# A state scan on VectorE whose second rotation is given to GpSimd

## The chip, the cores and the metric

One core of one Trainium2 chip. The metric is the device time of one execution in microseconds, of which the median of several runs is given. The engines are named TensorE (PE, with its weight loads as PEld), VectorE (DVE), ScalarE (ACT), GpSimd (POOL) and SyncE (SP, which only issues transfers here).

## The reference, cut to what matters

Two transformer-like blocks run one after the other on 512 positions of width 1024. The first block starts with a state-space mixer (S5), then a gated FFN, forgetting attention and a second FFN; the second block has two kinds of attention. Only the S5 mixer is touched. It has 64 groups of 16 channels; each group drives 64 complex states through a diagonal recurrence along time:

```python
bu_re = jnp.einsum('blgc,gpc->blgp', u_c, bb_re)
bu_im = jnp.einsum('blgc,gpc->blgp', u_c, bb_im)
...
_, _, hs_re, hs_im = lax.associative_scan(combine, (a_re, a_im, bu_re, bu_im), axis=1)
y = jnp.einsum('blgp,gcp->blgc', hs_re, cr) - jnp.einsum('blgp,gcp->blgc', hs_im, ci)
...
y = y + d_skip.astype(f32) * u.astype(f32)
y = jax.nn.gelu(y)
y = y * jax.nn.sigmoid(y @ w_glu.astype(f32))
return (y @ w_out.astype(f32)).astype(h.dtype)
```

The multiplier of the recurrence is complex, lambda = r e^(i theta). The kernel takes the angle out: it rotates the input back by theta k, scans real and imaginary parts each with a real coefficient, and rotates the scanned values forward again.

## The kernel before, in words

The program is written by hand, engine by engine, with semaphores between the engines; each engine runs its own list in the order in which it stands. Projections run in weight chunks of up to 128 x 2048, split into a rounded part (w_hi, ScalarE, L862) and a remainder (w_lo, VectorE, L1303), and TensorE makes three products of each (L461 to L463).

The S5 mixer has these stages. The input projection (s5_in) leaves u, which SP saves to DRAM (save_u, L356; the fourth save, u_saved[3], reads the buffer hn) and loads back in another layout as U (load_u, L361, eight transfers for each of eight tiles). VectorE meanwhile makes the table rot, the cosines and sines of theta k for 128 steps k (L1662 to L1684). Then comes the scan itself, eight tiles m of four state pairs each; four time positions are folded into a step, so a scan has 128 steps:

- TensorE multiplies U by Bm into two PSUM banks (from_input, L682, L691) and counts x_done. It also makes the direct term with Mt (L695).
- VectorE (loop at L1688): t1 and t2 are the products of the PSUM input with cosine and sine (L1697, L1698), a sum and a difference follow (L1700, L1701), then eight scans of 128 steps into t2 (L1704), with a single column of coef as the multiplier. The second rotation is two products of the scanned t2 with cosine and sine (L1709, L1710) and a difference and a sum (L1711, L1712) into X, which has two buffers. The last one counts x_ready.
- TensorE multiplies X by CL (from_states, L698, L703), and counts y_done.
- ScalarE copies the result out of PSUM (y_tile, L1098), SP writes it to DRAM and reads it back in the layout of a projection's input (L389 to L398), ScalarE applies gelu and rounds (gelu_tile, L1104), VectorE makes the remainders xn_lo (L1718), and TensorE starts the projection s5_glu.

GpSimd has little to do: two memsets (Bz and Mt), and the loads of adaw, the weights of the modulation, which VectorE consumes from s5_glu on. The first two of these are issued when rot is ready (L446), the others each when VectorE has used one (L451).

In one iteration of VectorE's loop everything stands in one queue:

```python
dve.wait_ge(x_done, m + 1)
if m:
    dve.wait_ge(x_ready, m)
TT(t1[:], b_in, c_k, ALU.mult)
```

The functions that the change touches, and what calls them:

Of the kernel before, what the change touches and what calls it, by code (L numbers as in the profile page):

```python
# [16 lines left out]
ALU = mybir.AluOpType  # L17
# [3 lines left out]
P = 128  # L21
S = 512
D = 1024
DT = D // P
# [9 lines left out]
NCK = S // TC  # L34
# [59 lines left out]
def row(t, m):  # L94

    return t[:, m] if isinstance(m, int) else t[:, bass.ds(m, 1)].rearrange("p o n -> p (o n)")
# [6 lines left out]
def build(nc, weights, ada_w, ada_k, cT, xT, c, params, consts, rope, s5p, s5bc, s5d, fox_f, out):  # L103
    with ExitStack() as ctx:
        build_in(ctx, nc, weights, ada_w, ada_k, cT, xT, c, params, consts, rope, s5p, s5bc, s5d, fox_f, out)
# [8 lines left out]
def build_in(ctx, nc, weights, ada_w, ada_k, cT, xT, c, params, consts, rope, s5p, s5bc, s5d, fox_f, out):  # L114
    place = [16512]

    def sb(name, shape, dt=F32):
        t = nc.alloc_sbuf_tensor_at(name, shape, dt, offset=place[0])
        place[0] += (int(np.prod(shape[1:])) * mybir.dt.size(dt) + 31) // 32 * 32
        return t  # L120

    def sem(name):
        return ctx.enter_context(nc.semaphore(name))
# [3 lines left out]
    xn_at = place[0]  # L127
# [14 lines left out]
    sq_at = place[0]  # L142
    sq = sb("sq", [P, 2, S])
    nt_at = place[0]
    nt, hn = sb("nt", [P, 2, S]), sb("hn", [P, 2, S])
    stat = sb("stat", [P, 4, 4])
    coef = sb("coef", [P, GP])
# [5 lines left out]
    def put(name, address, shape, dt=F32):  # L153
        assert address + int(np.prod(shape[1:])) * 4 <= 229344, (name, arena)
        return nc.alloc_sbuf_tensor_at(name, shape, dt, offset=address)

    def at(name, kib, shape, dt=F32):
        return put(name, arena + int(kib * 1024), shape, dt)
# [14 lines left out]
    rot = at("rot", 44, [P, 2, GP, NCK])  # L173
    rtmp = put("rtmp", ada_at, [P, 2, GP, 32])
    U = put("U", xn_at, [P, GP, NCK])
    t1, t2 = put("t1", xn_at + 16384, [P, 2, 4, NCK]), put("t2", xn_at + 20480, [P, 2, 4, NCK])
    X = put("X", xn_at + 24576, [P, 2, 2, 4, NCK])
    yT = rot[:, 0].rearrange("p (m g) k -> p m (g k)", g=4)
    g32 = rot[:, 1].rearrange("p (m g) k -> p m (g k)", g=4)
# [54 lines left out]
    cl_step, rot_ready, kt_sum = sem("cl_step"), sem("rot_ready"), sem("kt_sum")  # L234
    turned, turned_out, kt_done, kt_out, mt_in = sem("turned"), sem("turned_out"), sem("kt_done"), sem("kt_out"), sem("mt_in")
    u_saved, u_in, x_done, x_used, x_ready = [sem(f"u_saved{n}") for n in range(4)], [sem(f"u_in{m}") for m in range(DT)], sem("x_done"), sem("x_used"), sem("x_ready")
    y_done, y_out, y_saved, y_in = sem("y_done"), sem("y_out"), [sem(f"y_saved{b}") for b in range(2)], [sem(f"y_in{m}") for m in range(DT)]
    ada0_in = [sem(f"ada0_in{g}") for g in range(8)]
    g_done, gh_done, gl_done = sem("g_done"), sem("gh_done"), sem("gl_done")
# [197 lines left out]
    @block.gpsimd  # L437
    def _(pool):
        nc.gpsimd.memset(Bz[:], 0.0).then_inc(bz_clear, 1)
        pool.wait_ge(kt_done, 1)  # L440
        nc.gpsimd.memset(Mt[:], 0.0).then_inc(mt_clear, 1)
        pool.wait_ge(mt_in, 256)
        pool.dma_start(cvec[:], c.to_broadcast([P, D])).then_inc(in_c, 16)
        pool.wait_ge(rot_ready, 1)
        for b in range(2):
            pool.dma_start(adaw[:, b], ada_w[b]).then_inc(ada_in[b], 16)  # L446
        with pool.Fori(1, 40) as i:
            for b in range(2):

                pool.wait_ge(ada_used, i * 2 + (b + 15))  # L450
                pool.dma_start(adaw[:, b], row(ada_w.rearrange("n p k -> p n k"), i * 2 + b)).then_inc(ada_in[b], 16)  # L451
        pool.wait_ge(ada_used, 96)
        pool.dma_start(ropt[64:P, :], rope).then_inc(in_rope, 16)
# [841 lines left out]
    def _(dve):  # L1295
        V = nc.vector
        modf = mod[:].rearrange("p a t -> p (a t)")

        def split(j, b, words=2048):

            dve.wait_ge(split_hi, j * 2 + (b + 1))
            dve.wait_ge(done[b], done_value(j, -1))
            V.tensor_tensor(w_lo[:, b, 0:words], raw[:, b, 0:words], f32(w_hi[:, b, 0:words]), ALU.subtract).then_inc(split_lo, 1)  # L1303
# [241 lines left out]
        def link(ins):  # L1545
            steps[0] += 1
            ins.then_inc(s5_step, 1)
            dve.wait_ge(s5_step, steps[0])
# [3 lines left out]
        TT, TS, STT = V.tensor_tensor, V.tensor_scalar, V.scalar_tensor_tensor  # L1552
# [135 lines left out]
        for m in range(DT):  # L1688
            b_in = ps[:, m % 2 * 2:m % 2 * 2 + 2].rearrange("p r (g k) -> p r g k", g=4)
            c_k, s_k = (rot[:, i:i + 1, 4 * m:4 * m + 4].to_broadcast([P, 2, 4, NCK]) for i in range(2))  # L1690
            x = X[:, m % 2]
            if m == 1:
                split(2, 0)
            dve.wait_ge(x_done, m + 1)
            if m:
                dve.wait_ge(x_ready, m)
            TT(t1[:], b_in, c_k, ALU.mult)  # L1697
            TT(t2[:], b_in[:, ::-1], s_k, ALU.mult).then_inc(x_used, 1)  # L1698
            dve.wait_ge(x_used, m + 1)
            TT(t1[:, 0], t1[:, 0], t2[:, 0], ALU.add)  # L1700
            link(TT(t1[:, 1], t1[:, 1], t2[:, 1], ALU.subtract))  # L1701
            for ri in range(2):
                for g in range(4):
                    ins = V.tensor_tensor_scan(t2[:, ri, g], coef[:, 4 * m + g:4 * m + g + 1].to_broadcast([P, NCK]), t1[:, ri, g],  # L1704
                                               0.0, ALU.mult, ALU.add)
            link(ins)
            if m >= 2:
                dve.wait_ge(y_done, m - 1)
            TT(t1[:], t2[:], c_k, ALU.mult)  # L1709
            link(TT(x, t2[:, ::-1], s_k, ALU.mult))  # L1710
            TT(x[:, 0], t1[:, 0], x[:, 0], ALU.subtract)  # L1711
            TT(x[:, 1], t1[:, 1], x[:, 1], ALU.add).then_inc(x_ready, 1)  # L1712
        dve.wait_ge(x_ready, DT)
        for m in range(DT):
            dve.wait_ge(gh_done, m + 1)
# [202 lines left out]
        for n in range(18):  # L1918
            following = FIRST["osb_0"] + n // 4
            mla_period(n, later=(lambda: split_next(following)) if n % 4 == 1 else None)  # L1920
            if n and n % 4 == 0:
                m = n // 4 - 1
# [124 lines left out]
```

## Time and profile before

| | |
|---|---|
| Median of three runs | 1855.69 us (1853.98 to 1858.59) |
| Profiled execution, its own time | 1857.77 us |
| Its span, first to last instruction | 1856.1 us |
| Busy: TensorE, VectorE, ScalarE, GpSimd | 91%, 58%, 39%, 3% of the span |
| Mean granted clock of TensorE | 0.962 of full speed |

The times in the trace count from the span's start. A row of the order of time gives start, duration, engine, line, operation, output and inputs with their shape, how many instructions were merged, and in brackets how long the engine had been idle before and what released it. L12 is line 12 of the kernel before. Names lose their numbers: t1 and t2 are both "t".

### The profile page before, as it was taken

The page shows a single profiled execution, that of the slowest core. Times are in us where ns is not written, and L with a number is a line of the kernel's source. Part 1 is how long each engine was busy: PE and PEld are TensorE (multiplying, and loading weights), DVE is VectorE, ACT ScalarE, POOL GpSimd, SP SyncE. Part 2 cuts the span into 40 slices and gives each one's busy share as a digit, 9 for nine tenths or more (in the row PEclk, how much of TensorE's full clock was granted, in tenths as well). Part 3 has the DMA queues.
Part 4 walks back from the last instruction along what each step waited for, and adds up shares of the span by engine and source line. Part 5 has one row for each costly group of instructions (what it writes and reads, how often), then busy time and mean ns, then how long its engine had stood idle before and what let it go on. Part 6 is the DMA issues. An engine that isn't in the chain of part 4 may idle for free.

```text
span 1856.1 us, 23571 instructions
## 1 busy us (share of the span) xinstructions
PE 1696.0 (91%) x8816; PEld 1347.3 (73%) x8816; DVE 1084.2 (58%) x1653; ACT 715.8 (39%) x1090; POOL 47.2 (3%) x88
## 2 busy tenths in 40 slices
PE   6965797999999989999988999999989999888996
PEld 4764676888888767777667888888777777665785
DVE  6899667566556664545445554345664563646443
ACT  4511323332233333444434332233445764545331
POOL 0000010000000000000000000000000000000000
PEclk9988898999999989999998999999989999999998
DMA  7342465343444453334112222332222221211231
GB/s 285 114 114 87 129 210 190 119 152 130 164 144 142 130 175 128 128 120 136 60 49 82 97 79 87 105 108 70 94 91 69 69 69 49 71 52 58 65 106 46
DMA packets 54588, 202.85 MB, mean 109 GB/s; under 512 B 9440, under 2 KB 18016, under 8 KB 40944
## 3 DMA queue, kind: packets, MB, share of 16 engines
q1 hardware_dynamic: 42800, 159.21, 25.5%
q0 software_dynamic: 11712, 42.60, 6.8%
q8 instruction: 50, 0.82, 0.2%
q14 instruction: 26, 0.21, 0.0%
HBM read 194.81 MB, written 6.32 MB: 108 GB/s over the span
## 4 chain that ended last, share of the span: by engine, by line
PE 73%; DVE 11%; issue 6%; ACT 5%; DMA 4%; SPq 0%; DVEq 0%; ACTq 0%; POOLq 0%
PE ps L461 22%; PE ps L462 21%; PE ps L463 21%; DMA adaw<-in_ada_w 3%; ACT w_hi L862 3%; DVE w_lo L1303 2%; PE ps L552 2%; PE ps L561 2%; PE ps L573 2%; DVE t L1704 1%; PE ps L612 1%; ACT pw L965 1%; DMA h<-in_xT 1%; DVE t L1709 1%; DVE t L1697 1%
## 5 line engine op out<-in xcount | busy, mean ns | idle before, releaser
L461 PE MATMUL ps<-xn_hi,w_lo 128*128 128x512 f32 x1264 | 512.1, 405 | 25.7 <-DVE xn_lo L1434 10.3
L462 PE MATMUL ps<-xn_lo,w_hi 128*128 128x512 f32 x1264 | 499.0, 395 | 0.0
L463 PE MATMUL ps<-xn_hi,w_hi 128*128 128x512 f32 x1264 | 499.0, 395 | 0.0
L1303 DVE TENSOR_TENSOR w_lo<-raw,w_hi 128x2048 fp32r<-128x2048 f32 (+1 forms) x145 | 311.8, 2150 | 227.8 <-ACT w_hi L862 227.6
L862 ACT ACTIVATE w_hi<-raw 128x2048 fp32r<-128x2048 f32 (+1 forms) x145 | 260.1, 1794 | 135.2 <-PE ps L463 133.4
L461 PEld LDWEIGHTS ps<-xn_hi,w_lo 128*128 128x128 f32 x1264 | 241.7, 191 | 84.2 <-issue 20.4
L463 PEld LDWEIGHTS ps<-xn_hi,w_hi 128*128 128x128 f32 x1264 | 241.1, 191 | 52.2
L462 PEld LDWEIGHTS ps<-xn_lo,w_hi 128*128 128x128 f32 x1264 | 242.1, 192 | 46.4
L461 PE MATMUL ps<-act_hi,w_lo 128*128 128x512 f32 x352 | 139.7, 397 | 2.2 <-DVE w_lo L1303 2.2
L463 PE MATMUL ps<-act_hi,w_hi 128*128 128x512 f32 x352 | 139.2, 396 | 0.0
L462 PE MATMUL ps<-act_lo,w_hi 128*128 128x512 f32 x352 | 139.2, 395 | 0.0
L894 ACT ACTIVATE sq<-h 128x512 f32<-128x512 f32 (+1 forms) x48 | 29.8, 629 | 154.9 <-DVE h L1386 108.7
L956 ACT ACTIVATE sq<-ps 128x128 f32<-128x128 f32 (+3 forms) x128 | 55.2, 431 | 73.3 <-PE ps L561 73.2
L1173 ACT ACTIVATE apad<-ps 128x512 f32<-128x512 f32 x44 | 26.4, 601 | 145.9 <-PE ps L463 144.2
L461 PEld LDWEIGHTS ps<-act_hi,w_lo 128*128 128x128 f32 x352 | 66.1, 188 | 20.2 <-issue 4.5
L1386 DVE SCALAR_TENSOR_TENSOR h<-ps,mod,h 128x512 f32<-128x512 f32 (+1 forms) x48 | 35.4, 749 | 75.2 <-PE ps L463 73.2
L1793 DVE TENSOR_SCALAR cv<-apad,par 128x512 f32<-128x512 f32 x44 | 23.9, 544 | 93.9 <-ACT apad L1173 93.9
L463 PEld LDWEIGHTS ps<-act_hi,w_hi 128*128 128x128 f32 x352 | 66.1, 188 | 16.0
L462 PEld LDWEIGHTS ps<-act_lo,w_hi 128*128 128x128 f32 x352 | 66.1, 188 | 15.7
L1180 ACT ACTIVATE act_hi<-prod 128x512 f32 x44 | 27.8, 632 | 124.3 <-DVE prod L1802 123.0
L1322 DVE CUSTOM_DVE_ANT_0 adaw<-adaw,cvec 128x1024 f32<-128x1024 f32 x44 | 53.6, 1219 | 33.0 <-DMA adaw<-in_ada_w 33.0
L561 PE MATMUL ps<-ident,pw 128*128 128x128 f32 x320 | 56.7, 275 | 17.1 <-ACT sq L956 15.8
(355 smaller groups left out, 2379.8 us busy)
## 6 DMA issues: line engine op xcount, KB each, us to landing
raw<-in_weights SPq DMA_DIRECT2D x97, 1024.0 KB, 4.9
adaw<-in_ada_w POOLq DMA_DIRECT2D x80, 512.0 KB, 4.9
raw<-in_weights SPq DMA_DIRECT2D x16, 768.0 KB, 4.3
raw<-in_weights SPq DMA_DIRECT2D x16, 640.0 KB, 3.9
ada<-in_ada_k SPq DMA_DIRECT2D x8, 1024.0 KB, 16.0
fbias<-f_dram SPq DMA_DIRECT2D x16, 256.0 KB, 3.6
raw<-in_weights SPq DMA_DIRECT2D x8, 512.0 KB, 3.6
h<-in_xT SPq DMA_DIRECT2D x1, 2048.0 KB, 12.7
```

Of the source, the lines that this page charges most:

```text
L461: pe.matmul(bank, lo_w, hi_x, start=start, stop=False)
L462: pe.matmul(bank, hi_w, lo_x, start=False, stop=False)
L463: return pe.matmul(bank, hi_w, hi_x, start=False, stop=stop)
L552: pe.matmul(ps[:, 4 + a, 0:(i + 1) * P], q(pair, a)[:, i * P:(i + 1) * P], k(pair, a)[:, 0:(i + 1) * P], start=True, stop=False)
L561: mm = pe.transpose(ps[:, 6, t * P:(t + 1) * P], pw[:, u % 4, t * P:(t + 1) * P], ident[:])
L573: mm = pe.matmul(ps[a * 64:a * 64 + 64, 7, i * P:(i + 1) * P], v[:, t, hd * 64:(hd + 1) * 64], pt[:, a, t * P:(t + 1) * P], start=t == 0, ...
L862: A(w_hi[:, b, 0:words], raw[:, b, 0:words], ACT.Copy).then_inc(split_hi, 1)
L894: A(sq[:, r], src, ACT.Square).then_inc(sq_ready, 1)
L956: A(pt[:, u % 2, 0:w], ps[:, 6, 0:w], ACT.Copy).then_inc(pt_done, 1)
L1303: V.tensor_tensor(w_lo[:, b, 0:words], raw[:, b, 0:words], f32(w_hi[:, b, 0:words]), ALU.subtract).then_inc(split_lo, 1)
L1322: V.tensor_tensor_reduce(w, w, cvec[:], 1.0, 0.0, ALU.mult, ALU.add, modf[:, q:q + 1]).then_inc(ada_used, 1)
L1386: ins = V.scalar_tensor_tensor(dst, src, col(mod[:, gate], m + 2 * DT), dst, ALU.mult, ALU.add)
```

## The change

GpSimd takes the second rotation. Behind its two early loads of adaw it waits for u_saved[3], then, for each tile, for scanned (VectorE's scans of that tile), its own last x_ready and, from the third tile on, y_done of the tile that used the same X buffer. It makes both products, waits for them (x_step), and makes the difference and the sum, of which the second counts x_ready. Its scratch t3 lies in hn. VectorE's scans go to two buffers, t2a and t2b, in turn, and from the third tile on its second product waits for the x_ready of the tile that had the buffer before. Line numbers after the change are 13 to 19 higher in this part.

```diff
-    t1, t2 = put("t1", xn_at + 16384, [P, 2, 4, NCK]), put("t2", xn_at + 20480, [P, 2, 4, NCK])
+    t1 = put("t1", xn_at + 16384, [P, 2, 4, NCK])
+    t2 = [put("t2a", xn_at + 20480, [P, 2, 4, NCK]), put("t2b", sq_at, [P, 2, 4, NCK])]
+    t3 = put("t3", nt_at + 4096, [P, 2, 4, NCK])
...
+    scanned, x_step = sem("scanned"), sem("x_step")
...
             pool.dma_start(adaw[:, b], ada_w[b]).then_inc(ada_in[b], 16)
+        pool.wait_ge(u_saved[3], 16)
+        for m in range(DT):
+            c_k, s_k = (rot[:, i:i + 1, 4 * m:4 * m + 4].to_broadcast([P, 2, 4, NCK]) for i in range(2))
+            x, tm = X[:, m % 2], t2[m % 2]
+            pool.wait_ge(scanned, m + 1)
+            if m:
+                pool.wait_ge(x_ready, m)
+            if m >= 2:
+                pool.wait_ge(y_done, m - 1)
+            nc.gpsimd.tensor_tensor(t3[:], tm[:], c_k, ALU.mult).then_inc(x_step, 1)
+            nc.gpsimd.tensor_tensor(x, tm[:, ::-1], s_k, ALU.mult).then_inc(x_step, 1)
+            pool.wait_ge(x_step, 2 * m + 2)
+            nc.gpsimd.tensor_tensor(x[:, 0], t3[:, 0], x[:, 0], ALU.subtract)
+            nc.gpsimd.tensor_tensor(x[:, 1], t3[:, 1], x[:, 1], ALU.add).then_inc(x_ready, 1)
         with pool.Fori(1, 40) as i:
...
-            x = X[:, m % 2]
+            tm = t2[m % 2]
             if m == 1:
                 split(2, 0)
             dve.wait_ge(x_done, m + 1)
             if m:
-                dve.wait_ge(x_ready, m)
+                dve.wait_ge(scanned, m)
             TT(t1[:], b_in, c_k, ALU.mult)
-            TT(t2[:], b_in[:, ::-1], s_k, ALU.mult).then_inc(x_used, 1)
+            if m >= 2:
+                dve.wait_ge(x_ready, m - 1)
+            TT(tm[:], b_in[:, ::-1], s_k, ALU.mult).then_inc(x_used, 1)
             dve.wait_ge(x_used, m + 1)
...
-                    ins = V.tensor_tensor_scan(t2[:, ri, g], coef[:, 4 * m + g:4 * m + g + 1].to_broadcast([P, NCK]), t1[:, ri, g],
+                    ins = V.tensor_tensor_scan(tm[:, ri, g], coef[:, 4 * m + g:4 * m + g + 1].to_broadcast([P, NCK]), t1[:, ri, g],
                                                0.0, ALU.mult, ALU.add)
-            link(ins)
-            if m >= 2:
-                dve.wait_ge(y_done, m - 1)
-            TT(t1[:], t2[:], c_k, ALU.mult)
-            link(TT(x, t2[:, ::-1], s_k, ALU.mult))
-            TT(x[:, 0], t1[:, 0], x[:, 0], ALU.subtract)
-            TT(x[:, 1], t1[:, 1], x[:, 1], ALU.add).then_inc(x_ready, 1)
+            ins.then_inc(scanned, 1)
         dve.wait_ge(x_ready, DT)
```

VectorE, the third tile of the scan, before the change (t_100 is t1, t_101 is t2, and the scans are listed as SCALAR_TENSOR_TENSOR):

```order
L1697 TENSOR_TENSOR t_100<-ps,rot 128x1024 [waits x_ready,x_done]
L1698 TENSOR_TENSOR t_101<-ps,rot 128x1024
L1700 TENSOR_TENSOR t_100<-t_100,t_101 128x512 [waits x_used]
L1701 TENSOR_TENSOR t_100<-t_100,t_101 128x512
L1704 SCALAR_TENSOR_TENSOR t_101<-coef,t_100 128x128 [waits s5_step]
L1704 SCALAR_TENSOR_TENSOR t_101<-coef,t_100 128x128 x7
L1709 TENSOR_TENSOR t_100<-t_101,rot 128x1024 [waits y_done,s5_step]
L1710 TENSOR_TENSOR X<-t_101,rot 128x1024
L1711 TENSOR_TENSOR X<-t_100,X 128x512 [waits s5_step]
L1712 TENSOR_TENSOR X<-t_100,X 128x512
```

The same tile on VectorE in the changed kernel:

```order
L1714 TENSOR_TENSOR t_100<-ps,rot 128x1024 [waits scanned,x_done]
L1717 TENSOR_TENSOR t2a<-ps,rot 128x1024 [waits x_ready]
L1719 TENSOR_TENSOR t_100<-t_100,t2a 128x512 [waits x_used]
L1720 TENSOR_TENSOR t_100<-t_100,t2a 128x512
L1723 SCALAR_TENSOR_TENSOR t2a<-coef,t_100 128x128 [waits s5_step]
L1723 SCALAR_TENSOR_TENSOR t2a<-coef,t_100 128x128 x7
```

The last four instructions are gone, and the second product has a wait of its own, for GpSimd's x_ready.

```order
L449 DMA adaw<-in_ada_w 128x1024 [waits rot_ready]
L449 DMA adaw<-in_ada_w 128x1024
L459 ISA
L459 TENSOR_TENSOR t_103<-t2a,rot 128x1024 [waits scanned,u_saved3]
L460 TENSOR_TENSOR X<-t2a,rot 128x1024
L462 TENSOR_TENSOR X<-t_103,X 128x512 [waits x_step]
L463 TENSOR_TENSOR X<-t_103,X 128x512
...
L459 TENSOR_TENSOR t_103<-t2a,rot 128x1024 [waits y_done,x_ready,scanned]
L460 TENSOR_TENSOR X<-t2a,rot 128x1024
L462 TENSOR_TENSOR X<-t_103,X 128x512 [waits x_step]
L463 TENSOR_TENSOR X<-t_103,X 128x512
```

Thirty-two instructions stand here between the early loads and the loop of the later ones, where before there was none.

## Rows read from the trace of the kernel before

**Rows 1.** The page's chain that ended last: shares of the span by engine and line.
```profile
PE 73%; DVE 11%; issue 6%; ACT 5%; DMA 4%; SPq 0%; DVEq 0%; ACTq 0%; POOLq 0%
PE ps L461 22%; PE ps L462 21%; PE ps L463 21%; DMA adaw<-in_ada_w 3%; ACT w_hi L862 3%; DVE w_lo L1303 2%; PE ps L552 2%; PE ps L561 2%; PE ps L573 2%; DVE t L1704 1%; PE ps L612 1%; ACT pw L965 1%; DMA h<-in_xT 1%; DVE t L1709 1%; DVE t L1697 1%
```

**Rows 2.** Order of time, VectorE: one tile and the next one's start.
```profile
176.44 1.22 DVE L1697 TENSOR_TENSOR t<-ps,rot 128x1024 f32<-128x1024 f32 x1
177.58 1.21 DVE L1698 TENSOR_TENSOR t<-ps,rot 128x1024 f32<-128x1024 f32 x1
178.83 0.69 DVE L1700 TENSOR_TENSOR t<-t,t 128x512 f32<-128x512 f32 x1
179.44 0.69 DVE L1701 TENSOR_TENSOR t<-t,t 128x512 f32<-128x512 f32 x1
180.16 2.63 DVE L1704 TENSOR_TENSOR_SCAN t<-coef,t 128x128 f32<-128x128 f32 x8
182.82 1.22 DVE L1709 TENSOR_TENSOR t<-t,rot 128x1024 f32<-128x1024 f32 x1
183.97 1.22 DVE L1710 TENSOR_TENSOR X<-t,rot 128x1024 f32<-128x1024 f32 x1
185.22 0.69 DVE L1711 TENSOR_TENSOR X<-t,X 128x512 f32<-128x512 f32 x1
185.83 0.68 DVE L1712 TENSOR_TENSOR X<-t,X 128x512 f32<-128x512 f32 x1
186.62 1.23 DVE L1697 TENSOR_TENSOR t<-ps,rot 128x1024 f32<-128x1024 f32 x1
```

**Rows 3.** The chain in order of time, behind the last tile: start, duration, what.
```profile
196.00 0.69 DVE X L1712
196.74 3.44 PE ps L703 x32
200.20 0.61 ACT nt L1102
201.42 5.03 DMA y_dram<-nt
...
208.33 2.41 DMA rot<-y_dram
...
213.95 2.29 DVE w_lo L1303
```

**Rows 4.** Windows: length, busy us of PE, PEld, DVE, ACT, POOL (instructions), PEclk, DMA, GB/s.
```profile
120.00:140.00 20.00, 13.41 (x169) 12.96 (x171) 19.65 (x27) 1.17 (x2) 0.00 (x0) 0.79 0.26 79
140.00:160.00 20.00, 12.00 (x171) 11.28 (x169) 19.52 (x32) 3.79 (x7) 0.00 (x0) 0.87 0.39 124
180.00:200.00 20.00, 6.65 (x64) 6.33 (x64) 19.45 (x34) 3.28 (x6) 0.00 (x0) 0.66 0.19 53
220.00:250.00 30.00, 30.00 (x133) 24.81 (x132) 19.84 (x27) 9.56 (x11) 3.96 (x8) 1.00 0.64 216
```

**Rows 5.** Order of time, VectorE: beside the memset, the table's end, first tile, weight split.
```profile
87.28 1.23 DVE L1667 TENSOR_TENSOR rot<-rot 128x1024 f32<-128x1024 f32 x1
...
111.02 1.18 DVE L1670 TENSOR_TENSOR rot<-rot,rtmp 128x992 f32<-128x992 f32 x1
...
119.76 1.22 DVE L1709 TENSOR_TENSOR t<-t,rot 128x1024 f32<-128x1024 f32 x1
...
123.37 2.28 DVE L1303 TENSOR_TENSOR w_lo<-raw,w_hi 128x2048 fp32r<-128x2048 f32 x1
```

**Rows 6.** Order of time, SP's queue: loads of U, the fourth save, the last loads.
```profile
103.84 24.21 SPq L367 DMA_DIRECT2D U<-u_dram  x48
128.09 0.43 SPq L359 DMA_DIRECT2D u_dram<-hn  x1
133.03 7.33 SPq L367 DMA_DIRECT2D U<-u_dram  x16
```

**Rows 7.** Order of time, GpSimd: its two memsets and three places of its loads.
```profile
0.87 1.80 POOL L439 MEMSET Bz<- 128x2048 f32 x1 [0.29 <-POOLq L2041]
87.35 1.82 POOL L441 MEMSET Mt<- 128x2048 f32 x1 [84.68 <-PE ps L644]
...
112.57 1.04 POOL L446 DMA_DIRECT2D adaw<-in_ada_w  x2 [7.99 <-DVEq L1684]
218.06 0.53 POOL L451 DMA_DIRECT2D adaw<-in_ada_w  x1 [104.45 <-DVE mod L1322]
```

**Rows 8.** Order of time, TensorE: products with the states, last three tiles.
```profile
176.39 3.36 PE L703 MATMUL ps<-X,CL 64*64 64x127 f32 x32 [4.23 <-DVE X L1712]
186.57 3.39 PE L703 MATMUL ps<-X,CL 64*64 64x127 f32 x32 [6.82 <-DVE X L1712]
196.74 3.42 PE L703 MATMUL ps<-X,CL 64*64 64x127 f32 x32 [6.79 <-DVE X L1712]
```

More of the change, by code:

```diff
@@ L1695, in _ @@
             if m:
-                dve.wait_ge(x_ready, m)
+                dve.wait_ge(scanned, m)
             TT(t1[:], b_in, c_k, ALU.mult)
-            TT(t2[:], b_in[:, ::-1], s_k, ALU.mult).then_inc(x_used, 1)
+            if m >= 2:
+                dve.wait_ge(x_ready, m - 1)
+            TT(tm[:], b_in[:, ::-1], s_k, ALU.mult).then_inc(x_used, 1)
             dve.wait_ge(x_used, m + 1)
-            TT(t1[:, 0], t1[:, 0], t2[:, 0], ALU.add)
-            link(TT(t1[:, 1], t1[:, 1], t2[:, 1], ALU.subtract))
+            TT(t1[:, 0], t1[:, 0], tm[:, 0], ALU.add)
+            link(TT(t1[:, 1], t1[:, 1], tm[:, 1], ALU.subtract))
             for ri in range(2):
                 for g in range(4):
-                    ins = V.tensor_tensor_scan(t2[:, ri, g], coef[:, 4 * m + g:4 * m + g + 1].to_broadcast([P, NCK]), t1[:, ri, g],
+                    ins = V.tensor_tensor_scan(tm[:, ri, g], coef[:, 4 * m + g:4 * m + g + 1].to_broadcast([P, NCK]), t1[:, ri, g],
                                                0.0, ALU.mult, ALU.add)
-            link(ins)
-            if m >= 2:
-                dve.wait_ge(y_done, m - 1)
-            TT(t1[:], t2[:], c_k, ALU.mult)
-            link(TT(x, t2[:, ::-1], s_k, ALU.mult))
-            TT(x[:, 0], t1[:, 0], x[:, 0], ALU.subtract)
-            TT(x[:, 1], t1[:, 1], x[:, 1], ALU.add).then_inc(x_ready, 1)
+            ins.then_inc(scanned, 1)
         dve.wait_ge(x_ready, DT)
```

## The prediction

> **What bounds the kernel now.** I read the chain of work that ended last first [rows 1]: TensorE has 73% of it, VectorE 11%. VectorE's share includes the state scan (t L1704, L1709, L1697), and the change touches nothing else, so the question is when the scan ends. VectorE's order of time shows one tile of the eight [rows 2]: two products out of PSUM, two sums, eight scan pieces (one merged row), then the second rotation, L1709 to L1712, with no gap between rows. The next tile starts 10.18 us later (186.62 - 176.44), so inside the loop VectorE is the bound. The chain behind the last tile [rows 3] is a strict series: the last sum ends at 196.68, TensorE's L703 begins at 196.74, then the copy, a round trip through DRAM, gelu, and at 213.95 the weight split that the next projection's second chunk waits for. TensorE is solidly busy only from 220 on [rows 4]. While the scan runs it is idle a third to two thirds of the time, at a granted clock of 0.66 to 0.87, between its two levels of 1.2 and 2.4 GHz, and 1.00 once the next layer runs. So whatever moves the end of the last X moves everything behind it by as much: I count a shift of the scan's end one to one.
>
> The result therefore is the new time of the eighth x_ready against 196.7.
>
> **What goes from VectorE.** L1709 to L1712 of a tile: from 182.82 to 186.62, 3.80 us, eight times 30.4 us. What is left of a tile is 6.38 us (176.44 to 182.82). Were nothing put in its place, that would be the gain, but X now comes from GpSimd.
>
> **When GpSimd can begin.** Its first product waits for scanned 1 (the first scan ends at 119.76 [rows 5]) and for u_saved[3], because its scratch t3 lies in hn, the buffer which that transfer reads. SP issues the transfer at 128.09 behind 48 loads of U, and its own wait for it ends at 133.03 [rows 6]. So GpSimd stands still until 133.0, 13 us longer than VectorE did with the same tile. Behind a semaphore GpSimd needs some 0.4 us: VectorE's L1670 ends at 112.20, GpSimd's transfer starts at 112.57 [rows 5, 7]. First product: 133.4. VectorE runs ahead meanwhile: tile 0, the weight split (2.28 us, as before [rows 5]), tile 1 scanned at 128.4; then its second product of tile 2 waits for x_ready 1, since only two scan buffers exist. Behind that wait stand its sums and scans, and behind those the next tile.
>
> **What one GpSimd tile costs.** Two products of 1,024 elements and two sums of 512. The trace shows no GpSimd arithmetic; the nearest row is its memset of 2,048 elements, 1.82 us [rows 7], 0.91 us per 1,024 for one operand streamed. A product has three operands. Lower end: all stream at once, p = 0.91. Upper end: one after the other, p = 2.72. I take 2.27, the middle between two passes (1.82: the reads take turns, the write runs beneath) and three, nearer to the upper end because in the memset nothing but a write is streamed and there is already no time to spare. Sums are half of that, so four instructions are 3p = 6.81 us. Two of GpSimd's own waits stand in each tile (x_step ahead of the sums, x_ready ahead of the next tile), 0.4 each: 7.6 us for a tile alone.
>
> The Trainium skill (GPSIMD Engine Reference, 3.1) gives 4497 ns for a two-input add of 2,048 float32, an estimate of 2.25 per 1,024: by it the sum would come out the same. The same page (2.1) speaks of some 6 us for first use of freshly loaded code; the 19 us for which GpSimd stands idle ahead of 133.0 would cover it, and if they did not, the sum would be 6 us longer.
>
> **Do the two engines run at once?** This is the term that decides. While GpSimd works on tile m, VectorE has tile m+1 to do: its second product out of PSUM (1.2 us, one SBUF operand), then two sums and eight scan pieces that each read two SBUF tiles, 3.99 us together (178.83 to 182.82) [rows 2]. 
>
> The Trainium skill (SBUF — State Buffer, "Who interferes with whom") says that a VectorE instruction with two SBUF inputs contends with a GpSimd instruction that reads SBUF, not with one that only writes, and that the later one blocks in full. The memset row agrees with the second half; no run here shows the first. By that rule the sum is the one below, and without it the first rival.
>
> **The sum.** Tile 0 on GpSimd has no VectorE work against it (VectorE stands at x_ready 1): 133.4 + 6.81 + 0.4 = 140.6. Six tiles in turns: 6.81 + 3.99 + 0.4 (the wait ahead of the first product; the one ahead of the sums is filled by VectorE) = 11.2 each, 67.2, to 207.8. Tile 7 has VectorE quiet again: 7.6, to 215.4. Against 196.7 that is **18.7 us later**. The weight split and SP's round trips keep their places; TensorE's work per tile (L703 3.4 us at the low clock [rows 8], some 3 us of input products) fits into 11.2; GpSimd's later loads of adaw, now queued behind the rotation, wait for VectorE at 218.06 [rows 7] anyway, which is behind the last x_ready in either order. These cost nothing while the loop ends before that wait, as it must. The profiled execution took 1857.77 (span 1856.1), so 1876.5; the median of the runs is 2.1 lower: **1874.4 us**.
> With p at its ends the same sum is 24p + 160.9: p = 2.72 gives 226.2, +29.5 us, 1885.2; p = 1.82 gives 204.6, +7.9, 1863.6. Turn-taking breaks even at p = 1.49.
>
> **Rivals.** (0.3% here is 5.6 us, about what a measurement of this kernel tells from no change.)
> 1. *No contention, p near 2.27.* Then VectorE's 5.2 us behind x_ready hide under GpSimd's 7.6. The end is 133.4 + 8 x 7.2 + 7 x 0.4 = 193.9, 2.8 us earlier: 1852.9, no change to be measured. For it: the memset row. Against it: that row only writes. Chance 0.16.
> 2. *No contention and a quick GpSimd*, the case on the other side. Place: the products L459 and L460 of the new kernel; price: p = 1.82, two passes, so a tile of 5.46 + 0.4, and 133.4 + 8 x 5.86 + 7 x 0.4 = 183.1: 13.6 us earlier, 1842. It decides (faster by over 0.3%) from p below 2.15. At p = 0.91 VectorE paces the loop with 6.38 us a tile, from 133.4 + 3.1 on, and the end is 177, 1836. For it: the memset's rate, and that GpSimd has nothing else to do. Chance 0.12.
> 3. *Only the sums collide.* The scan pieces take one operand from a single repeated column of coef; if that does not count, VectorE's contended time is 1.3 us. Six tiles of 6.81 + 0.8 + 1.3 = 8.9 give 133.4 + 7.2 + 53.4 + 7.6 = 201.6, +4.9: 1860.6, just inside no change. Chance 0.10.
>
> **How the numbers follow.** Full turn-taking has 0.62. It and half a tenth from cases 1 and 3 with a slower p are slower by over 0.3%: 0.67; case 2 is faster: 0.12; the rest is the same: 0.21. The forecast's own range is 1864 to 1886, from the two values of p. For 8 in 10 the range must also take in rivals 1 and 3, so it reaches from 1851, a little below rival 1, to 1886; outside it lies most of rival 2, and a p above three passes or a late start.
>
> **What would show it.** GpSimd's first product at 133.4 and not at 119.8; its products at about 2.3 us from start to start in the first and the last tile, where VectorE is quiet; from tile 1 to 6 a distance of 11.2 us between first products, with VectorE's sums or scan pieces stretched well over 0.69 and 0.40 us, or GpSimd's products stretched by the same time. If the distance is 7.6 us and VectorE's rows keep their lengths, the turn-taking is wrong; if the last and first tile are not 7.6 us, p is. If the distance between L703 of the last tile and the split behind it (17.2 us in [rows 3]) changes, the one-to-one shift is wrong.

## The result, and the profile after

The changed kernel takes 1869.76 us (median of four runs, 1869.44 to 1871.46); the one before, measured beside it, 1854.84. The ratio is 1.0083, with a 95% interval from 1.0065 to 1.0101: 14.9 us slower. The forecast was 1874.4 in a range from 1851 to 1886. The profiled execution took 1871.46 us with a span of 1869.6.

In the changed kernel the products of the second rotation are L459 and L460 on GpSimd, its difference and sum L462 and L463; on VectorE L1714 and L1717 are the products out of PSUM, L1719 and L1720 the sums, L1723 the scans. In some of the experiments' kernels these numbers are 1 to 3 lower.

GpSimd's order of time in the changed kernel, the first tile, the second, the fourth, the start of the fifth, and the last (start, duration, engine, line, operation; in brackets the idle time before it and its releaser):

```profile
131.28 2.33 POOL L459 TENSOR_TENSOR t<-t2a,rot 128x1024 f32<-128x1024 f32 x1 [17.73 <-DMA u_dram<-hn]
133.58 2.33 POOL L460 TENSOR_TENSOR X<-t2a,rot 128x1024 f32<-128x1024 f32 x1
135.99 1.26 POOL L462 TENSOR_TENSOR X<-t,X 128x512 f32<-128x512 f32 x1
137.21 1.26 POOL L463 TENSOR_TENSOR X<-t,X 128x512 f32<-128x512 f32 x1
138.61 2.35 POOL L459 TENSOR_TENSOR t<-t2b,rot 128x1024 f32<-128x1024 f32 x1
...
159.58 2.36 POOL L459 TENSOR_TENSOR t<-t2b,rot 128x1024 f32<-128x1024 f32 x1 [2.57 <-DVE t2b L1723]
161.89 2.36 POOL L460 TENSOR_TENSOR X<-t2b,rot 128x1024 f32<-128x1024 f32 x1
164.33 1.59 POOL L462 TENSOR_TENSOR X<-t,X 128x512 f32<-128x512 f32 x1
165.88 1.70 POOL L463 TENSOR_TENSOR X<-t,X 128x512 f32<-128x512 f32 x1
170.15 2.41 POOL L459 TENSOR_TENSOR t<-t2a,rot 128x1024 f32<-128x1024 f32 x1 [2.57 <-DVE t2a L1723]
...
201.92 2.35 POOL L459 TENSOR_TENSOR t<-t2b,rot 128x1024 f32<-128x1024 f32 x1 [2.57 <-DVE t2b L1723]
...
207.87 1.26 POOL L463 TENSOR_TENSOR X<-t,X 128x512 f32<-128x512 f32 x1
```

Alone (first and last tile) a tile takes 7.2 us (131.28 to 138.47). Beside VectorE the distance from tile to tile is 10.57 us (159.58 to 170.15): in 2.57 of these GpSimd stands idle and waits for VectorE's scans, and its difference and sum are stretched from 1.26 to 1.59 and 1.70.

VectorE's order of time in the changed kernel, beside GpSimd's fourth tile, and the weight split behind the scan:

```profile
159.60 1.23 DVE L1714 TENSOR_TENSOR t<-ps,rot 128x1024 f32<-128x1024 f32 x1
160.74 1.22 DVE L1717 TENSOR_TENSOR t2a<-ps,rot 128x1024 f32<-128x1024 f32 x1
161.99 2.80 DVE L1719 TENSOR_TENSOR t<-t,t2a 128x512 f32<-128x512 f32 x1
164.72 1.74 DVE L1720 TENSOR_TENSOR t<-t,t2a 128x512 f32<-128x512 f32 x1
166.50 3.58 DVE L1723 TENSOR_TENSOR_SCAN t2a<-coef,t 128x128 f32<-128x128 f32 x8
...
226.47 2.29 DVE L1320 TENSOR_TENSOR w_lo<-raw,w_hi 128x2048 fp32r<-128x2048 f32 x1 [1.17 <-ACT w_hi L879]
```

These answer to [rows 2]. The products, with one operand in PSUM, keep their 1.23 us while GpSimd runs beside them. The sums, 0.69 us before, take 2.80 and 1.74, and read together the two fences show why: L1719 comes up at 161.99, just behind the start of GpSimd's second product (161.89, done at 164.25); it ends at 164.79, 0.54 us behind that. L1720 comes up at 164.72, when L462 has begun (164.33, to 165.92), and ends at 166.46, again 0.54 behind. The first scan piece meets L463. The two lists run in turns wherever VectorE's instruction has two SBUF operands. A shared tile is not the reason: L1714 reads rot while L459 reads rot as well (159.60 and 159.58), and keeps its length.

What stands behind the last x_ready moves as [rows 3] said: the weight split that started at 213.95 now starts at 226.47 (the last line), 12.5 us later, for a scan whose end moved by 12.4 (196.69 to 209.13); from the last x_ready to the split it is 17.3 us in both. GpSimd's first later load of adaw moved with it, from 218.06 [rows 7] to 230.59, so queueing it behind the rotation cost nothing.

### The profile page after: what moved, and what is told of

The parts are those of the page before. It is cut to its first block, busy times and chain, and to the rows that moved or that the text cites. A ratio compares the mean times of both kernels' runs of the same rounds, so it can differ in the third digit from the quotient of the medians.

```text
span 1869.6 us, 23575 instructions
## 1 busy us (share of the span) xinstructions
PE 1698.9 (91%) x8816; PEld 1349.7 (72%) x8816; DVE 1081.6 (58%) x1621; ACT 716.3 (38%) x1090; POOL 109.5 (6%) x120
## 4 chain that ended last, share of the span: by engine, by line
PE 72%; DVE 10%; issue 6%; ACT 5%; DMA 4%; SPq 1%; POOL 1%; DVEq 0%; ACTq 0%; POOLq 0%
PE ps L478 22%; PE ps L479 21%; PE ps L480 21%; DMA adaw<-in_ada_w 3%; ACT w_hi L879 3%; DVE w_lo L1320 2%; PE ps L569 2%; PE ps L578 2%; PE ps L590 2%; SPq L370 1%; DVE t L1719 1%; PE ps L629 1%; ACT pw L982 1%; DMA h<-in_xT 1%; DVE t2a L1723 1%
## 5 line engine op out<-in xcount | busy, mean ns | idle before, releaser
L468 POOL DMA_DIRECT2D adaw<-in_ada_w x78 | 41.4, 531 | 636.2 <-DVE adat L1344 349.0
```

## The experiments

The theory under test: a VectorE instruction that reads two SBUF tiles and a GpSimd instruction that reads SBUF at all exclude each other. Rivals: any work on GpSimd slows VectorE; the late start is the loss; the scan's repeated column is no operand in this sense. The scan's end and the time of all kernels, each against the kernel before measured beside it; the distance and the scan's end are read from one profiled execution:

| kernel | distance of tiles, us | scan's end, us | median, us | ratio to before (interval) |
|---|---|---|---|---|
| before | 10.18 | 196.7 | 1854.8 to 1856.4 | |
| the change | 10.57 | 209.1 | 1869.76 | 1.0083 (1.0065 to 1.0101) |
| e1, one operand in PSUM | 7.38 | 190.1 | 1851.70 | 0.9974 (0.9964 to 0.9984) |
| e2, early start | 10.57 | 205.0 | 1866.43 | 1.0054 (1.0039 to 1.0070) |
| e3, GpSimd writes alone | 7.73 | 194.3 | 1856.50, one run | |
| e4, e1 and e2 | 7.36 | 181.4 | 1842.53 | 0.9924 (0.9911 to 0.9938) |
| e5, only the scans read two tiles | 9.3 | 201.3 | 1862.05 | 1.0030 (1.0019 to 1.0040) |
| e6, GpSimd copies | 10.98 | 214.1 | 1874.39, one run | |

**e1: VectorE's loop with one SBUF operand at most.** The second product is made in place in PSUM without the swap of real and imaginary part, which the sums do instead:

```diff
-                pe.wait_ge(x_used, q - 1)
+                pe.wait_ge(scanned, q - 1)
...
-            TT(tm[:], b_in[:, ::-1], s_k, ALU.mult).then_inc(x_used, 1)
+            TT(b_in, b_in, s_k, ALU.mult).then_inc(x_used, 1)
             dve.wait_ge(x_used, m + 1)
-            TT(t1[:, 0], t1[:, 0], tm[:, 0], ALU.add)
-            link(TT(t1[:, 1], t1[:, 1], tm[:, 1], ALU.subtract))
+            TT(b_in[:, 1], t1[:, 0], b_in[:, 1], ALU.add)
+            link(TT(b_in[:, 0], t1[:, 1], b_in[:, 0], ALU.subtract))
...
-                    ins = V.tensor_tensor_scan(tm[:, ri, g], coef[:, 4 * m + g:4 * m + g + 1].to_broadcast([P, NCK]), t1[:, ri, g],
+                    ins = V.tensor_tensor_scan(tm[:, ri, g], coef[:, 4 * m + g:4 * m + g + 1].to_broadcast([P, NCK]), b_in[:, 1 - ri, g],
```

> VectorE's second product, its sums and the scans' input stay in the PSUM bank of the tile (in place), so that no VectorE instruction of the loop reads two SBUF tiles; GpSimd's part, its start and all waits between them as in the changed kernel, only the PSUM bank is held until the scans are done. Theory (VectorE instructions with two SBUF inputs and GpSimd's reading instructions take turns): VectorE's sums back to about 0.69 us and its scan pieces to 0.40, GpSimd's instructions 2.33 and 1.26 us in every tile, 7.2 us from tile to tile in place of 10.6, last x_ready at about 131.3 + 8 x 7.25 = 189 in place of 209.1, so some 20 us under the changed kernel and 7 under the one before: about 1848 us. Rival (GpSimd's work slows VectorE whatever it reads, or GpSimd waits for something else in the loop): distance stays at 10 to 10.6 us, 1866 to 1870 us.

Measured: 1851.70 us, 18.1 under the changed kernel and 4.4 under the one before. VectorE and then GpSimd, from the trace of e1, one tile on each:

```profile
153.24 1.23 DVE L1717 TENSOR_TENSOR ps<-ps,rot 128x1024 f32<-128x1024 f32 x1 [0.87 <-POOL X L463]
154.51 0.69 DVE L1719 TENSOR_TENSOR ps<-t,ps 128x512 f32<-128x512 f32 x1
155.11 0.69 DVE L1720 TENSOR_TENSOR ps<-t,ps 128x512 f32<-128x512 f32 x1
155.84 2.60 DVE L1723 TENSOR_TENSOR_SCAN t2a<-coef,ps 128x128 f32<-128x128 f32 x8
```

```profile
153.34 2.36 POOL L459 TENSOR_TENSOR t<-t2b,rot 128x1024 f32<-128x1024 f32 x1
155.66 2.36 POOL L460 TENSOR_TENSOR X<-t2b,rot 128x1024 f32<-128x1024 f32 x1
158.10 1.27 POOL L462 TENSOR_TENSOR X<-t,X 128x512 f32<-128x512 f32 x1
159.32 1.27 POOL L463 TENSOR_TENSOR X<-t,X 128x512 f32<-128x512 f32 x1
160.72 2.37 POOL L459 TENSOR_TENSOR t<-t2a,rot 128x1024 f32<-128x1024 f32 x1
```

Both engines run at once and nothing is stretched; GpSimd never waits for a scan. The instructions are as many as in the changed kernel, with the same elements. So it is the operands' place that costs, not the load on the two engines. e1 also moves what VectorE writes into PSUM; e5 below writes its sums into SBUF at full speed, so the reads matter and not the writes. The time was 4 us above the expectation although the scan's end, 190.1, was close to it (189): see the part on the prediction.

**e2: the early start alone.** t3 goes to a part of w_lo that is free during the scan:

```diff
-    t3 = put("t3", nt_at + 4096, [P, 2, 4, NCK])
+    t3 = put("t3", ada_at - 8192, [P, 2, 4, NCK])
...
-        pool.wait_ge(u_saved[3], 16)
```

> The changed kernel with t3 in a part of w_lo that is free during the scan, and without the wait for u_saved[3]; nothing else. Theory (turns): GpSimd starts at about 119.9 in place of 131.3, but now tile 0 too has VectorE's weight split (two SBUF inputs, 2.3 us) and its tile 1 against it; distance between tiles still 10.6 us; last x_ready at 201 to 204, 1862 to 1865 us. Rival (the late start is the loss): last x_ready 11.4 us earlier than 209.1, at 197.7, 1858 us, which is level with the kernel before within noise.

Measured: 1866.43 us, scan's end 205.0, both about 1 us above the theory's ranges (1862 to 1865 and 201 to 204) and far from the rival's 1858 and 197.7. In this execution VectorE's first product of the scan started at 115.42, in the changed kernel's at 113.58; the edit touches nothing that stands ahead of it, and these 1.8 us account for the excess. GpSimd and VectorE in e2, the first instructions:

```profile
121.85 4.30 POOL L458 TENSOR_TENSOR t<-t2a,rot 128x1024 f32<-128x1024 f32 x1 [6.48 <-DVE t2a L1722]
126.12 2.33 POOL L459 TENSOR_TENSOR X<-t2a,rot 128x1024 f32<-128x1024 f32 x1
```

```profile
121.69 2.26 DVE L1319 TENSOR_TENSOR w_lo<-raw,w_hi 128x2048 fp32r<-128x2048 f32 x1
123.87 1.21 DVE L1713 TENSOR_TENSOR t<-ps,rot 128x1024 f32<-128x1024 f32 x1
125.00 1.21 DVE L1716 TENSOR_TENSOR t2b<-ps,rot 128x1024 f32<-128x1024 f32 x1
126.25 2.75 DVE L1718 TENSOR_TENSOR t<-t,t2b 128x512 f32<-128x512 f32 x1
```

Here the order is the other way round: VectorE's weight split, with two SBUF operands, began 0.16 us ahead, and GpSimd's first product waited for its end: 4.30 us in place of 2.33. Of the 9.4 us by which GpSimd begins earlier (131.28 to 121.85), only 4.1 arrive at the scan's end; tile 0 is no longer alone and takes 12.5 us in place of 7.3 (121.85 to 134.35). The wait for u_saved[3] was part of the loss, the smaller one: 4.1 us at the scan's end, where e1 gives back 19.0.

**e3: GpSimd writes alone.** Its four instructions of a tile become eight memsets (`nc.gpsimd.memset(t3[:], 0.0)` and the same on X, four times).

> GpSimd's four instructions of a tile are replaced by eight memsets of 1024 elements into t3 and X, about 0.95 us each, so about as long as before but writing alone; the second rotation is left out. Theory (only GpSimd's reading takes turns with VectorE): VectorE's sums 0.69 us, its eight scans 2.63 us although GpSimd is busy beside them; distance 7.6 to 8 us; last x_ready near 193. Rival (any GpSimd work beside VectorE costs): sums of 1.7 to 2.8 us and a distance of 10 to 11 us as in the changed kernel.

Measured: distance 7.73 us, 1856.50 us in one run. VectorE and GpSimd in e3:

```profile
149.18 0.69 DVE L1718 TENSOR_TENSOR t<-t,t2b 128x512 f32<-128x512 f32 x1
149.79 0.68 DVE L1719 TENSOR_TENSOR t<-t,t2b 128x512 f32<-128x512 f32 x1
150.51 2.63 DVE L1722 TENSOR_TENSOR_SCAN t2b<-coef,t 128x128 f32<-128x128 f32 x8
```

```profile
148.99 0.95 POOL L461 MEMSET X<- 128x1024 f32 x1
149.99 0.95 POOL L460 MEMSET t<- 128x1024 f32 x1
150.89 0.95 POOL L461 MEMSET X<- 128x1024 f32 x1
```

GpSimd waits for nothing but its own last memset (at most 0.2 us), and a tile takes it 7.67 us alone (132.69 to 140.36) and 7.73 beside VectorE, while VectorE's two-operand rows have the lengths of [rows 2]. Writing does not take turns; the rival of any GpSimd work falls. The time is a single run and carries no weight here.

**e4: e1 and e2 together**, with the wait for the scan buffer just ahead of the scans:

```diff
             TT(t1[:], b_in, c_k, ALU.mult)
+            TT(b_in, b_in, s_k, ALU.mult).then_inc(x_used, 1)
+            dve.wait_ge(x_used, m + 1)
+            TT(b_in[:, 1], t1[:, 0], b_in[:, 1], ALU.add)
+            link(TT(b_in[:, 0], t1[:, 1], b_in[:, 0], ALU.subtract))
             if m >= 2:
                 dve.wait_ge(x_ready, m - 1)
             for ri in range(2):
```

> e1 and e2 together, and VectorE's wait for the free scan buffer put just ahead of the scans, which alone write it. Theory: GpSimd from 119.9 on without a pause and 7.2 to 7.3 us a tile, VectorE's 6.4 us hidden: last x_ready at 178 to 182, 15 to 19 us under the kernel before, 1836 to 1842 us. Rival (turns are not what costs): as e2, 1858 to 1865 us. A third possibility, that the scan's end no longer sets the time behind it (SP's round trips or U's loads do): x_ready as early as said, but the weight split behind it less than 15 us earlier.

Measured: 1842.53 us, 13.6 under the kernel before and 27 under the changed one; it beats both, and lies 0.5 above the theory's range. The scan ends at 181.4 as expected, and the weight split behind it (last line) starts at 198.70, 15.3 us earlier than in [rows 3], so the third possibility does not hold:

```profile
120.68 4.30 POOL L458 TENSOR_TENSOR t<-t2a,rot 128x1024 f32<-128x1024 f32 x1 [6.30 <-DVE t2a L1722]
129.99 2.36 POOL L458 TENSOR_TENSOR t<-t2b,rot 128x1024 f32<-128x1024 f32 x1
137.36 2.35 POOL L458 TENSOR_TENSOR t<-t2a,rot 128x1024 f32<-128x1024 f32 x1
...
198.70 2.29 DVE L1319 TENSOR_TENSOR w_lo<-raw,w_hi 128x2048 fp32r<-128x2048 f32 x1 [1.17 <-ACT w_hi L878]
```

The first product still waits for the weight split, the only two-operand instruction left on VectorE's side; from the second tile on GpSimd goes at 7.36 us a tile. It is now GpSimd that paces the loop: behind the first tile it never waits for VectorE.

**e5: only the scans with two tiles**, to test the third rival: as e1, but the sums write t1 in SBUF and the scans read it there.

```diff
-            TT(b_in[:, 1], t1[:, 0], b_in[:, 1], ALU.add)
-            link(TT(b_in[:, 0], t1[:, 1], b_in[:, 0], ALU.subtract))
+            TT(t1[:, 0], t1[:, 0], b_in[:, 1], ALU.add)
+            link(TT(t1[:, 1], t1[:, 1], b_in[:, 0], ALU.subtract))
...
-                    ins = V.tensor_tensor_scan(tm[:, ri, g], coef[:, 4 * m + g:4 * m + g + 1].to_broadcast([P, NCK]), b_in[:, 1 - ri, g],
+                    ins = V.tensor_tensor_scan(tm[:, ri, g], coef[:, 4 * m + g:4 * m + g + 1].to_broadcast([P, NCK]), t1[:, ri, g],
```

> As e1, but the sums write t1 in SBUF again and the scans read it there beside the repeated column of coef: of VectorE's loop only the eight scan pieces have two SBUF operands (one of them the column). Theory (the column counts as an operand): the first scan pieces stretched up to a GpSimd instruction, sums at 0.69 us; distance between tiles 7.2 + 8 x 0.33 = 9.8 us, last x_ready near 204, 1863 to 1867 us. Rival (third rival of the prediction: the column does not count): scans 2.6 us in every tile, distance 7.4, last x_ready near 190, 1850 to 1853 us as e1.

Measured: distance 9.3 us, scan's end 201.3, 1862.05 us, a little better than the theory's numbers and far from the rival's. VectorE in e5:

```profile
150.03 0.69 DVE L1719 TENSOR_TENSOR t<-t,ps 128x512 f32<-128x512 f32 x1
150.64 0.68 DVE L1720 TENSOR_TENSOR t<-t,ps 128x512 f32<-128x512 f32 x1
151.35 5.49 DVE L1723 TENSOR_TENSOR_SCAN t2b<-coef,t 128x128 f32<-128x128 f32 x8
```

The sums are whole again, the scans take 5.49 us in place of 2.63. In e1 the same column stood beside an operand in PSUM, and the scans took 2.60 us. So a column that is repeated along the row counts as an SBUF operand.

**e6: GpSimd reads one operand.** The four instructions become eight copies out of the scan buffer (`nc.gpsimd.tensor_copy(t3[:], tm[:])` and one into X with the halves swapped, four times).

> As the changed kernel with GpSimd's four instructions of a tile replaced by eight copies of 1024 elements out of the scan buffer into t3 and X; each reads one operand and writes one; the second rotation is left out. If a copy takes about a microsecond, GpSimd is busy some 8 us a tile. Theory (a GpSimd instruction that reads at all takes turns): VectorE's sums stretched to 1.2 us or more, some scan pieces too, distance 8 + 3.4 = about 11 us. Rival (only two reads collide): sums 0.69, scans 2.63, distance 8 us as in e3.

Measured: a copy takes 1.04 us, distance 10.98 us, 1874.39 us in one run. VectorE in e6:

```profile
153.26 1.29 DVE L1718 TENSOR_TENSOR t<-t,t2b 128x512 f32<-128x512 f32 x1
154.48 1.52 DVE L1719 TENSOR_TENSOR t<-t,t2b 128x512 f32<-128x512 f32 x1
156.03 5.73 DVE L1722 TENSOR_TENSOR_SCAN t2b<-coef,t 128x128 f32<-128x128 f32 x8
```

GpSimd in e6, the starts of the first, second, third and fourth tile:

```profile
131.78 1.04 POOL L460 COPY t<-t2a 128x1024 f32<-128x1024 f32 x1 [18.26 <-DMA u_dram<-hn]
...
140.21 1.04 POOL L460 COPY t<-t2b 128x1024 f32<-128x1024 f32 x1 [0.16 <-POOL X L461]
...
150.89 1.04 POOL L460 COPY t<-t2a 128x1024 f32<-128x1024 f32 x1 [1.34 <-DVE t2a L1722]
...
161.87 1.04 POOL L460 COPY t<-t2b 128x1024 f32<-128x1024 f32 x1 [1.65 <-DVE t2b L1722]
```

One read on GpSimd's side is enough. A tile of copies alone takes 8.43 us (131.78 to 140.21), beside VectorE 10.98 (150.89 to 161.87): 2.6 us more, where the products of the changed kernel lose 3.2 against e1 (10.57 - 7.38).

## Why the prediction was right, and where its sizes were off

The deciding term, turn-taking, was right, and it was right for the reason given: reading collides, writing does not. The trace of before held only the second half (its memset row, [rows 7]), which e3 shows again; e1, e5 and e6 show the first. The stated range, 1851 to 1886, also takes in rivals 1 and 3, so it is not the time that decides between them but the distance of the tiles and the stretched rows. What the Trainium skill (SBUF — State Buffer, "Who interferes with whom") says, that a VectorE instruction with two SBUF inputs contends with a GpSimd instruction that reads SBUF and that the contention is an exclusive lock, agrees with these runs: in the changed kernel a sum of VectorE ends 0.54 us behind the end of the GpSimd product that it met, and in e2 a GpSimd product of 4.30 us ends behind the split.

By the steps of the sum:

- *Start at 133.4.* Measured 131.28. The save of u landed 3.2 us behind its issue and not 4.9, and GpSimd took up the semaphore in less than 0.1 us, not 0.4. Worth 2.1 us.
- *Price of GpSimd's instructions, p = 2.27.* Measured 2.30 from start to start, the sum 1.22: four come to 7.04 us against 6.81. That 2.27 came so near was in part luck: it was a middle value, and the rows gave only 0.91 to 2.72. The picture of equal passes behind it does not hold: in e6 a copy, which reads and writes, takes 1.04 us against 0.95 for a memset, so one read costs next to nothing beside the write, while the product, with its second operand, takes 1.3 us more (2.30 against 0.98 from start to start). The Trainium skill's 4497 ns for 2,048 elements (GPSIMD Engine Reference, 3.1), by an estimate 2.25 per 1,024, was as near. A tile alone took 7.33 us with both waits, against 7.6; the waits are 0.1 to 0.2 us each, where 0.4 had been read from the start of a DMA behind a semaphore.
- *Distance of 11.2 in turns.* Measured 10.57, the first of the six 10.37. Six tiles come to 63.3 us in place of 67.2. Per tile GpSimd's own part is 0.2 dearer and the wait 0.3 cheaper, and VectorE's 3.99 us count only 3.4 (10.57 less 7.04 and a wait of 0.1). The difference lies in the sums: the two, 0.69 us each, lengthen GpSimd's difference and sum by 0.33 and 0.44 (1.59 and 1.70 in place of 1.26), and the step had added them in full; the scans cost 2.57 of idle time for their 2.63.
- *Scan's end.* 209.1 in place of 215.4; the shift was 12.4 us, forecast 18.7. The miss of 6.3 is in the terms above: 2.1 in the start, 3.9 in the six tiles, and 0.3 in tiles 0 and 7 together (0.1 longer and 0.4 shorter than forecast).
- *One to one behind the scan.* The split behind it moved by 12.5 us, the whole span by 13.5 between the two profiled executions (1856.1 to 1869.6). The medians differ by 14.9; the profiled execution of before lay 2.9 us above its median, that of the change 1.7. A scan's end is read from one execution, so the span of that same execution belongs beside it. Taken so, the span moved by -7.2 in e1 and by -15.2 in e4, where the scan's end moved by -6.6 and -15.3, and in all seven kernels the two agree within 2 us. The step held to that measure. That the time came out nearer to the forecast (4.6 us) than the scan's end (6.3) is luck: the rest that the scan does not account for happened to add to the time. Part of it can be seen far behind the scan, in the next lines.

GpSimd's transfer behind the last modulation weight, then the first normalised tile two layers later, before and after; the first pair differs by 11.05 us, the second by 13.63:

```profile
895.86 0.54 POOL L453 DMA_DIRECT2D ropt<-in_rope  x1 [20.18 <-DVE mod L1322]
...
1362.69 1.41 DVE L1442 SCALAR_TENSOR_TENSOR nt<-h,gain,ps 128x512 f32<-128x512 f32 x2
```

```profile
906.91 0.54 POOL L470 DMA_DIRECT2D ropt<-in_rope  x1 [20.18 <-DVE mod L1339]
...
1376.32 1.41 DVE L1459 SCALAR_TENSOR_TENSOR nt<-h,gain,ps 128x512 f32<-128x512 f32 x2
```

Windows of before and of the changed kernel in the same stretch of the attention (length, busy us of PE, PEld, DVE, ACT, POOL, then PEclk, DMA, GB/s):

```profile
910.00:925.00 15.00, 14.54 (x100) 9.38 (x102) 6.70 (x27) 6.61 (x19) 0.00 (x0) 1.00 0.02 7
```

```profile
921.00:936.00 15.00, 14.67 (x79) 9.34 (x78) 6.13 (x24) 5.94 (x17) 0.00 (x0) 0.81 0.02 8
```

The granted clock is 0.81 there in place of 1.00, and TensorE gets through 79 matmuls in place of 100 (0.81 lies between its two levels of 1.2 and 2.4 GHz). In the 15 us ahead of these windows TensorE was busy alike, 11.70 us before and 11.71 after, at 1.00 and 0.96. In e1 the like window has 0.93. From the first line to the second it is 466.8 us in the trace of before and 468.7 to 469.4 in the seven others. From the second line to the end of the span it is 493.3 to 493.4 us in before, the change, e2 and e5, and 490.6 to 490.7 in e1, e3, e4 and e6. So single executions differ by 2 to 3 us in stages that the change does not touch. Why the clock dips there is open, and with one trace of before it is not shown that the change has to do with it.

Of the rivals, *no contention* and *a quick GpSimd* fell with the stretched sums and p = 2.3, and *only the sums collide* with e5 and with the distance of 10.57 us, where it had 8.9. What rival 1 would have given was made true by e1: its distance of 7.38 us is the 7.6 of the working with the shorter waits.

## What to carry to other kernels

Work given to GpSimd is hidden behind VectorE only as far as VectorE's instructions have at most one SBUF operand, or GpSimd's do not read. Before moving elementwise work there, count the other engine's two-operand time beside it and add it (here 3.4 us of 3.99 in each tile); if the sum exceeds what was taken away, first bring one operand of each VectorE instruction into PSUM, as e4 does (0.76% faster than the kernel before). And look where the scratch tile lies: a buffer that some transfer still reads set GpSimd's start here, and moving it was worth 8.7 us at the scan's end once the turns were gone (e4 against e1, which also has VectorE's wait later).

## What the runs showed of the hardware that was not expected

- A GpSimd product of 128x1024 float32 took 2.33 us, a copy 1.04, a memset 0.95; a sum of 512 1.26. The first product was no longer than the later ones (2.33 at 131.28), so a cost of first use does not show behind 17.7 us of waiting; nor behind 6.5 us in e2, where what the product takes above 2.33 is the split's.
- A waiting instruction's row starts when it could have begun: GpSimd's 4.30 us in e2 and VectorE's 2.80 us in the changed kernel count the other engine's time as busy. GpSimd's 109.5 us busy in the changed kernel's page (47.2 before) are no measure of its work.
- A VectorE scan reads its input from PSUM as fast as from SBUF: eight pieces in 2.60 us against 2.63, and sums with one operand and the output in PSUM take the same 0.69 us.
